# Row loads that wait for the first weights, pooling moved one head later, and casts of keys and values moved to GpSimd

**Profiler page.** How to read it: one execution, slowest core, us unless ns; L and a number is a source line. 1 busy time by engine, 2 the same in 40 slices (tenths; PEclk the granted TensorE clock), 3 DMA queues, 4 the chain that set the end, 5 groups by cost and what they waited for, 6 DMA issues and landing times.

```text
span 2197.9 us, 36680 instructions; the slowest of 8 cores (2178.7 to 2197.9 us)
## 1 busy us (share of the span) xinstructions
PE 1943.9 (88%) x11784; PEld 1011.9 (46%) x11784; DVE 984.0 (45%) x1909; ACT 1161.8 (53%) x1537; POOL 605.7 (28%) x894
## 2 busy tenths in 40 slices
PE   2699999999897799999779989999998886899998
PEld 1454454454443244454445545545555442444443
DVE  3455554554542311356635545464545423321226
ACT  3166667776776533213246666676766756211124
POOL 1243233222202223321033434334233122223210
PEclk9899999999999999999989999999999999999999
DMA  7903413512515256559543654437366344234217
GB/s 164 123 25 44 62 30 44 67 31 40 68 35 63 19 114 115 90 116 227 181 50 52 71 60 61 57 50 84 51 72 76 57 64 39 23 39 39 20 68 259
DMA packets 327600, 162.01 MB, mean 74 GB/s; under 512 B 240572, under 2 KB 312252, under 8 KB 327416
## 3 DMA queue, kind: packets, MB, share of 16 engines
q0 software_dynamic: 238208, 63.45, 30.8%
q1 hardware_dynamic: 89208, 96.22, 14.4%
HBM read 171.77 MB, written 51.30 MB: 101 GB/s over the span
## 4 chain that ended last, share of the span: by engine, by line
PE 73%; ACT 7%; DMA 6%; issue 6%; DVE 4%; POOL 2%; SPq 1%; DVEq 0%; ACTq 0%; POOLq 0%
PE psP L918 11%; PE psZ L1070 10%; PE psP L1070 8%; PE psP L929 8%; PE psZ L997 6%; PE psP L958 5%; PE psO L1053 5%; PE psZ L1010 5%; PE psZ L1026 5%; ACT AT L1148 4%; PE psO L1070 3%; DMA W<-w_in 2%; DVE acc L1283 2%; DMA y_p<-o 2%; PE psZ L1082 1%
## 5 line engine op out<-in xcount | busy, mean ns | idle before, releaser
L1148 ACT ACTIVATE AT<-psZ 128x1024 bf16<-128x1024 f32 (+3 forms) x344 | 304.6, 885 | 283.1 <-PE psZ L1026 255.3
L1283 DVE TENSOR_TENSOR acc<-acc,SP 128x512 bf16<-128x512 bf16 (+3 forms) x584 | 262.6, 450 | 411.4 <-ACT SP L1143 380.6
L918 PE MATMUL psP<-hT,W 128*128 128x512 bf16 (+1 forms) x1792 | 395.1, 356 | 28.4 <-DMA W<-w_in 10.7
L1136 ACT ACTIVATE E<-psZ 128x1024 f32<-128x1024 f32 (+3 forms) x344 | 304.1, 884 | 112.2 <-PE psZ L997 57.2
L1143 ACT ACTIVATE SP<-E 128x1024 bf16<-128x1024 f32 (+3 forms) x344 | 313.6, 912 | 0.2
L929 PE MATMUL psP<-W,hT 128*128 128x256 bf16 x2048 | 259.1, 274 | 5.2 <-DVE qT L1211 2.7
L1334 POOL DMA_DIRECT2D W<-w_in x128 | 114.0, 904 | 476.2 <-PE psP L918 279.9
L918 PEld LDWEIGHTS psP<-hT,W 128*128 128x128 bf16 x1792 | 158.1, 98 | 188.4 <-issue 38.9
L997 PE MATMUL psZ<-qT,kT 128*128 128x512 bf16 (+3 forms) x640 | 179.2, 351 | 62.0 <-ACT AT L1148 61.7
L929 PEld LDWEIGHTS psP<-W,hT 128*128 128x128 bf16 x2048 | 198.5, 98 | 58.5 <-issue 10.0
L1026 PE MATMUL psZ<-acc,negones 128*128 128x512 bf16 (+3 forms) x576 | 160.8, 345 | 50.7 <-DVE acc L1283 49.3
(11 more groups left out here) (156 smaller groups left out, 2568.9 us busy)
## 6 DMA issues: line engine op xcount, KB each, us to landing
W<-w_in POOLq DMA_DIRECT2D x128, 256.0 KB, 8.2
k_p<-kvst SPq DMA_DIRECT2D x128, 128.0 KB, 1.9
v_p<-kvst SPq DMA_DIRECT2D x128, 128.0 KB, 2.1
xt<-xp SPq DMA_DIRECT2D x32, 512.0 KB, 4.5
o<-xp SPq DMA_DIRECT2D x32, 512.0 KB, 5.9
y_p<-o SPq DMA_DIRECT2D x32, 512.0 KB, 5.1
xs<-xp SPq DMA_DIRECT2D x16, 512.0 KB, 15.0
cst<-ck POOLq DMA_DIRECT2D x32, 256.0 KB, 7.1
```

The source lines that it names most:

```text
L918: ins = e.matmul(ps[u.b][:, 0:p.wd], lhsT=W[p.u.slot][:, kc, col, :], rhs=hT[:, kc, p.t0:p.t0 + p.wd], start=kc == 0, stop=kc == KC - 1)
L1136: e.activation(out=E[i % 2][0:K, a:b], in_=psZ[z.b // 2][0:K, a:b], func=AF.Exp).then_inc(s_e, 1)
L1148: e.activation(out=ATb[0:K, a:b], in_=psZ[z.b // 2][0:K, a:b], func=AF.Exp).then_inc(free[z.b], 1)
L1283: e.tensor_tensor(out=un["out"][0:K, a0:a0 + n], in0=un["in"][0:K, a0:a0 + n], in1=sp[0:K, off:off + n], op=ALU.add).then_inc(s_acc, 1)
```

**Timings so far.**

| what | value |
|---|---|
| times of three runs | 2191.8, 2385.28, 2492.12 us |
| the profiled execution: its own time, and its span | 2199.41 us, 2197.9 us |
| busy share of the span: TensorE, VectorE, ScalarE, GpSimd | 88%, 45%, 53%, 28% |
| TensorE's share of the chain that ended last | 73% |
| first projection with the first weights (L918) starts | 41.20 us |
| first attention matmul (L997) starts | 108.69 us |
| TensorE busy from 0 to 55 us, and from 55 to 110 us | 15.96 us, 38.27 us |
| mean busy share of the DMA engines in these two stretches | 0.74, 1.00 |

**Task.**

```python
h = rmsnorm(x, norm_g)                     # x: 2048 rows of 1024 per stream
q, k, v, ga, u, gb, mg = split(h @ w_in)   # 8 x 1024 columns; k and v are outputs too
att = stick_breaking(q, k, v)              # 8 heads of 128, strictly causal
pb = multi_scale_pool(u, buf) @ w_pool * pool_scale  # 4 groups of 256, windows 2, 4, 8, 16
gate = sigmoid(mg)
m = gate[:, :D] * ((att * silu(ga)) @ w_br_a) + gate[:, D:] * ((pb * silu(gb)) @ w_br_b)
y = rmsnorm(x + m @ w_out, final_g)
# a sample stream of 64 rows runs over 4096 cached keys and values, and 15 cached pooling rows
```

**Change tried.** The first stream gets 11 row buffers for 8. Rows 4 and later are loaded only once the first weights (slot 0) have landed, and the cached pooling rows are read early. Slot 2's weights, loaded before behind row 11, are issued after the last projection of head 0, with the pooling matrices behind them. In the first stream the pooling halves and their gates move one head later. A weight load that follows the last u group of a slot is issued behind that group's pooling sum. hT of the first stream is copied out of PSUM by ScalarE instead of VectorE. VectorE's copy into kvst frees the PSUM bank at once; GpSimd casts ktokb and vtok from kvst and signals with a new semaphore, on which the transposes, attention's value matmuls and the second-next use of that kvst wait.

```diff
-NXS = 8
+NXS = 11
-HALVES = {0: [0], 1: [1], 2: [2], 3: [3], 4: [4], 5: [5], 6: [], 7: [6, 7]}
+HALVES = [{0: [], 1: [0], 2: [1], 3: [2], 4: [3], 5: [4], 6: [5], 7: [6, 7]},
+          {0: [0], 1: [1], 2: [2], 3: [3], 4: [4], 5: [5], 6: [], 7: [6, 7]}]
...
-                pieces = group("u", s, 0, u, tc, t0, wd, ("u", s, g, tc, j), last=end and j == 1, j=j, p=p)
+                pieces = group("u", s, 0, u, tc, t0, wd, ("u", s, g, tc, j), j=j, p=p)
...
                     add("pool", s=s, g=g, j=j, x=x)
+                    if end and j == 1:
+                        load_next(u.slot)
...
-            for k in range(1, NXS - 1):
-                plan_xin(s, order[k], 0)
+            for k in range(1, NXS):
+                plan_xin(s, order[k], 0, 0 if k < 4 else 64)
+                if k == 3:
+                    add("sload")
...
-                if k in (11, 14):
-                    load_next(2 if k == 11 else 1)
-                    plan[-1].x = dict(hn=k)
+                if k == 14:
+                    load_next(1)
+                    plan[-1].x = dict(hn=k, use=None)
...
-            add("scales")
             while gi < len(prj):
                 run_pieces(prj[gi])
                 gi += 1
+            load_next(2)
+            plan[-1].x = dict(hn=count["norm"], use=PU[(s, 0)].last)
+            add("scales")
...
                 elif p.kind == "kt":
-                    w.wait_ge(free[x["src"].b], x["src"].k + 1)
+                    w.wait_ge(s_kvb, x["src"])
...
+                elif p.kind == "norm_ev" and p.s == 0:
+                    u = p.use
+                    w.wait_ge(full[u.b], u.f)
+                    e.activation(out=hT[:, :, p.tt * 128:p.tt * 128 + p.rows], in_=pst3(u.b)[:, :, 0:p.rows],
+                                 func=AF.Copy).then_inc(free[u.b], 1)
...
                     w.wait_ge(s_kv[sl], 32 * (p.n // 2))
+                    w.wait_ge(s_kvb, x["kvb"])
                     w.wait_ge(full[u.b], u.f)
-                    e.tensor_copy(out=kvst[sl][:, :, :, :].rearrange("p j t c -> p t j c"), in_=pv)
-                    e.tensor_copy(out=vtok[p.h % 2][:, p.tt:p.tt + 2, :], in_=pv[:, :, 1, :])
-                    e.tensor_copy(out=ktokb[:, p.tt % 8:p.tt % 8 + 2, :], in_=pv[:, :, 0, :]).then_inc(free[u.b], 1)
+                    e.tensor_copy(out=kvst[sl][:, :, :, :].rearrange("p j t c -> p t j c"), in_=pv).then_inc(free[u.b], 1)
...
+                elif p.kind == "kv_ev":
+                    sl = p.n % 2
+                    w.wait_ge(free[p.use.b], p.use.k + 1)
+                    e.tensor_copy(out=ktokb[:, p.tt % 8:p.tt % 8 + 2, :], in_=kvst[sl][:, 0, :, :])
+                    e.tensor_copy(out=vtok[p.h % 2][:, p.tt:p.tt + 2, :], in_=kvst[sl][:, 1, :, :]).then_inc(s_kvb, 1)
...
                 elif p.kind == "xin":
...
+                    w.wait_ge(s_w[0], x["w0"])
```

More of the change, by code:

```diff
@@ L177, in build_nc @@
     cst = [alloc("cst%d" % i, [128, GS, 128], BF16) for i in range(NCU)]
-    spt = nc.alloc_sbuf_tensor_at("spt", [16, D], F32, offset=(part_d + 31) // 32 * 32)
     offs["at"] = region
@@ L200, in build_nc @@
     assert offs["at"] <= region
+    spt = nc.alloc_sbuf_tensor_at("spt", [16, D], F32, offset=gb_at + 8192)
     psZ = [nc.alloc_psum_tensor("psZ%d" % i, [128, 1024], F32) for i in range(2)]
@@ L298, in build_nc, with plan_xin @@
     x_read = [(0, 0)] * (NXS + NXL)
-    def plan_xin(s, tt, mt):
+    def plan_xin(s, tt, mt, w0=0):
         b = tick("xfirst") % NXS if s == 0 else NXS + tick("xlate") % NXL
@@ L304, in plan_xin @@
         xin_q.append(add("xin", s=s, tt=tt, n=b, rows=128 if tt < TT else DS,
-                         x=dict(fill=x_fill[b], mt=mt, sq=x_read[b][0], hn=x_read[b][1], pod=count.get("pout", 0))))
+                         x=dict(fill=x_fill[b], mt=mt, sq=x_read[b][0], hn=x_read[b][1], w0=w0, pod=count.get("pout", 0))))
     def plan_stats(s, tt):
@@ L337, in build_nc @@
     ready = {}
+    kvb_at = {}
     def group(kind, s, h, u, tc, t0, wd, key, last=False, j=0, **kw):
@@ L355, in evac @@
         def evac():
-            add(kind + "_ev", s=s, h=h, tc=tc, t0=t0, wd=wd, j=j, n=tick("kv") if kind == "skv" else 0, use=hold["use"], x=dict(kw))
+            n = tick("kv") if kind == "skv" else 0
+            add(kind + "_ev", s=s, h=h, tc=tc, t0=t0, wd=wd, j=j, n=n, use=hold["use"], x=dict(kw, kvb=kvb_at.get(n - 2, 0)))
             ready[key] = hold["use"]
@@ L377, in evac @@
             n = tick("kv")
-            add("kv_ev", s=s, h=h, tt=2 * t2, n=n, use=hold["use"])
-            ready[("v", s, h, t2)] = hold["use"]
-        return [("pe", 0.87, half(0)), ("pe", 0.87, half(1)), ("ev", 1.55, evac)]
+            add("kv_ev", s=s, h=h, tt=2 * t2, n=n, use=hold["use"], x=dict(kvb=kvb_at.get(n - 2, 0)))
+            ready[("v", s, h, t2)] = kvb_at[n] = tick("kvb") + 1
+        return [("pe", 0.87, half(0)), ("pe", 0.87, half(1)), ("ev", 0.7, evac)]
     def kt_group(s, h, g):
@@ L432, in pool_groups, with pool @@
             for j in range(2):
-                pieces = group("u", s, 0, u, tc, t0, wd, ("u", s, g, tc, j), last=end and j == 1, j=j, p=p)
-                def pool(p=p, j=j):
+                pieces = group("u", s, 0, u, tc, t0, wd, ("u", s, g, tc, j), j=j, p=p)
+                def pool(p=p, j=j, end=end):
                     x = dict(p, u=ready[("u", s, g, p["tc"], j)], lev=count.get("lev", 0), nfix=count.get("fix", 0),
@@ L487, in lump @@
         silu_done[(s, h)] = tick("silu") + 1
-        for half in HALVES[h]:
+        for half in HALVES[min(s, 1)][h]:
             for f in gate_groups(s, half):
@@ L580, in head_extras @@
             gr = proj_groups(s, h + 1) if h + 1 < NH else []
-            bg = [pool_groups(s, half) for half in HALVES[h]]
+            bg = [pool_groups(s, half) for half in HALVES[min(s, 1)][h]]
             flat = []
@@ L810, in build_nc @@
             for k in range(len(order)):
-                if k + NXS - 1 < len(order):
-                    plan_xin(s, order[k + NXS - 1], 0)
                 if k + 1 < len(order):
                     plan_stats(s, order[k + 1])
+                if k + NXS < len(order):
+                    plan_xin(s, order[k + NXS], 0)
                 plan_turn()
-                if k in (11, 14):
-                    load_next(2 if k == 11 else 1)
-                    plan[-1].x = dict(hn=k)
+                if k == 14:
+                    load_next(1)
+                    plan[-1].x = dict(hn=k, use=None)
                 while gi < len(prj) and gi < (k - 3) * len(prj) / 16:
@@ L825, in build_nc @@
                 gi += 1
+            load_next(2)
+            plan[-1].x = dict(hn=count["norm"], use=PU[(s, 0)].last)
+            add("scales")
+            for half in range(2):
+                add("spool", half=half, use=pj_bank())
         else:
@@ L829, in build_nc @@
                 run_pieces(it)
-        if s == LAST:
-            for half in range(2):
-                add("spool", half=half, use=pj_bank(), x=dict(hn=count["norm"]))
         plan_attention(s)
@@ L856, in build_nc @@
         s_spt = sem("spt_in")
+        s_kvb = sem("kv_bf16")
         s_kv = [sem("kv%d_out" % i) for i in range(2)]
@@ L1042, in tensor @@
                             if x["kind"] == "p":
-                                u = ready[("v", s, h, kb // 2)]
-                                w.wait_ge(free[u.b], u.k + 1)
+                                w.wait_ge(s_kvb, ready[("v", s, h, kb // 2)])
                                 v_ap = vtok[h % 2][:, kb, :]
@@ L1204, in vector @@
                                            op0=ALU.mult, op1=ALU.mult).then_inc(s_hn, 1)
-                elif p.kind == "norm_ev":
+                elif p.kind == "norm_ev" and p.s > 0:
                     w.wait_ge(full[u.b], u.f)
@@ L1332, in gpsimd @@
                         w.wait_ge(s_hn, x["hn"])
+                        if x["use"] is not None:
+                            w.wait_ge(full[x["use"].b], x["use"].f)
                     for j, (src, c0) in enumerate(p.u.src):
@@ L1429, in sync @@
                     e.dma_start(out=g_bc[:], in_=norm_g.partition_broadcast(128)).then_inc(s_g, 16)
-                elif p.kind == "spool" and p.half == 0:
-                    w.wait_ge(s_hn, x["hn"])
+                elif p.kind == "sload":
                     e.dma_start(out=spt[0:POOLBUF, :], in_=spool).then_inc(s_spt, 16)
```

**Effect.** New time over old: 0.9961, so close to no change.

| kernel | median of its runs, us | ratio to the kernel before | 95% interval |
|---|---|---|---|
| before | 2194.33 | 1 | |
| changed | 2186.38 | 0.9961 | 0.9952 to 0.9971 |

The change made the kernel 0.4% faster, by about 8 us. Some executions have one die slowed; the ratios leave them out, the medians do not.

What follows compares the result with a forecast made beforehand. The prediction took TensorE to bound the kernel, with most gain before attention: 8 (weights) + 9 (rows) + 8 (last cast) + 7 (casts) = 32 us off 2191.8, so 2160 us, range 2120 to 2200 us, 8 times in 10.

Steps and rivals of the forecast that it cites:

- strongest way to the other side: GpSimd's in-order queue: 32 key transposes per two streams wait about 3 us, 96 us lost, about 2256 us; slower by over 2%: 0.09.
- beside a share of 28%: GpSimd: 256 more casts, each below its 1060 ns sum, fit beside its 28% busy share; no cost counted.
- The first weights, 8 us: Before attention: with fewer row loads in flight, weights land well before 41 us; 8 of 10.7 us won.
- the row waits, 9 us: Before attention: 9 of the 18.7 us TensorE waits for rows after the first are won.
- so projections start while rows still arrive: Before attention: early weights let projections begin during row loads; credited 8 us on weights and 9 on rows.
- The last cast, 8 us: End of first stage: slot 2's load leaves the stretch where stores were caught among weight loads; 8 of 10.2 us won.
- The gates, no gain: Ahead of attention: 8.77 us of gate matmuls only move to a later head, where TensorE is nearly full; no gain.
- The casts in the steady state, 7 us: Steady state: VectorE loses 53.2 and 53.1 us of casts; 7 us of these 106 credited to TensorE.
- wait less: Steady state: banks come free 0.8 us sooner in 128 groups, attention's sums wait less behind VectorE's casts; within the 7 us.
- the forecast's 32 us: Whole kernel: total predicted gain, 8 + 9 + 8 + 7 us, off the shortest time before, 2191.8 us.

**Why the prediction was wrong.**

It said 2160 us, 1.5% faster; the kernel took 2186.4 us, 0.4% faster. The direction was right, the size was not.

- **The main cause: a gain of about 30 us was there, and the order of GpSimd's work gave back some 21 of it.** The step that failed is the one that put GpSimd's side at nothing because the casts fit "beside a share of 28%". With the weight issue put back ahead of the last pooling sum and the first zeroing of attention's sums put ahead of the postponed weights, the otherwise unaltered change took 2165.5 us, a ratio of 0.9861. Of the 20.9 us between that and 2186.4, the weight issue behind the sums makes 16.7 (2182.2 to 2165.5 us, that edit alone) and the late zeroing 4.2 (2186.4 to 2182.2; this part is not clear of the noise). The prediction's sum had no term for either. Its strongest way to the other side did name casts behind a sum or an issue, but priced only the waits of the key transposes, 32 of 3 us. In the changed kernel these were 15 stops, 9.8 us in all. The other prices were waits for zeroed sums (57.2 us on the mean of the cores, 45.8 with both edits) and for weights that landed late, and matmuls at half clock around some of the stops: in the two attention stretches of one core the early issue saved 7.2 us of TensorE's idle time and 5.9 us of its busy time for the same matmuls.
- **The first weights, 8 us, and the row waits, 9 us.** The weights came 13 us earlier on the mean of the cores (25.3 against 38.3), as the mechanism said. But row 4 had been made to wait for them, and the plan puts its transposes ahead of the first projection, so the projection came only 4.4 us earlier (33.9 against 38.3). The step "so projections start while rows still arrive" brought a third of that: the gate itself held the row that the projection stands behind. The wait for weights became a wait for a row. Weights and rows behind the first together held TensorE for 28.5 us before and 21.5 us after, so 7 us were won where 17 were counted.
- **The last cast, 8 us.** The wait went, as predicted, but the 10.2 us were those of the slowest core; the mean of the cores was 5.6 us before and 0.2 after. That it was slot 2's load that had to leave is not shown: with the casts alone moved, and that load in its old place, the wait was 0.3 us on the mean. All in all the first stage shrank by 16.3 us on the mean of the cores (94.5 to 78.2) where the prediction counted 25.
- **The gates, no gain.** With the GpSimd order mended, the first stream's seven heads took 566.4 us, against 564.5 before: moving a pooling half with its gates one head later, together with the casts in these heads, costs and brings almost nothing, as predicted.
- **The casts in the steady state, 7 us.** Wrong place. With the casts alone moved the kernel took 2185.1 us (0.9967), but that came from the first stage (94.5 to 83.1 us on the mean of the cores), where VectorE held up rows and key transposes. In the heads the casts brought nothing: seven heads went from 564.5 to 568.0 us in the first stream and from 665.6 to 661.9 in the second. The step that failed is that attention's sums would "wait less" behind VectorE: TensorE's waits for them were 50.6 us before and 50.4 with the casts moved.
- **A term that was missing: the pooling rows.** TensorE waited 12.0 us for them ahead of the second stream. Read early, that wait vanished; with this part alone the kernel took 2182.0 us (0.9945), more than the whole change brought. The prediction looked only at the first 175 us and at whole-kernel groups, while this wait is the fifth largest in TensorE's list.

The means of the cores close the sum. From the kernel before to the change with GpSimd's order mended, the first stage won 15.9 us and the second stream's heads 15.4, of which the pooling rows alone make 13.6; the first stream's heads lost 1.9 and the rest won 1.1: 30.5 us. The order as it was gave back 13.3 us in the first stream's heads and 8.1 in the second's. That the mended change comes close to the forecast's 32 us is luck: the first stage brought 16 of 25, the casts in the heads none of 7, and the pooling rows made up for them.

What stays open: why the early zeroing moved the end by less than it shortened the first stream's heads; the effect of the early issue without the early zeroing; and what the gate on the rows, the postponed weights, ScalarE's copies of hT and the later pooling halves bring one by one. None of these was run alone.

**What to carry to other kernels.**

Before moving work to an engine that is 28% busy, list what else stands in that engine's order and who waits for its small steps: here a 0.5 us zeroing behind a 4.7 us sum and 3.55 us of issues stopped the bound engine for 3.4 us, and for 1.5 us with the issues ahead of the sum. An issue belongs where its engine would wait anyway (here ahead of a long sum rather than behind it, worth 16.7 us), and a gate on a load must not hold the row that the gated-for work is planned behind. And read the whole list of the bound engine's waits once: one 12 us wait far from the change's main stage was the largest gain of any part that was run alone.

The Trainium skill, in "DMA: Bandwidth & Descriptors", section "SWDGE vs HWDGE vs iDMA", says that a transfer that casts can only be issued from GpSimd. The weights here are cast from f32 to bf16 on the way, so by that page their issue cannot leave GpSimd's order, and only its place there is free; no run here tried another engine.

**What was not expected of the hardware.**

The four issues of one slot hold GpSimd for 3.55 us (0.90 us each), while the data lands 6.9 us after an issue in the median of the changed kernel. The Trainium skill, in "Perfetto Trace Analysis", section "DMA Instruction — SWDGE (GPSIMD)", says that the profiled end of such an instruction is when its descriptors are written, not when the data has moved; this trace agrees.

Stops of TensorE cost more than their length here. At 1280 to 1295 us of the changed kernel, around stops of 2.4 and 4.4 us, the granted clock read 0.66, 0.50 and 0.50; where the same work runs with the weights issued ahead of the sum it read 1.00. Over both attention stretches of one core the late issue brought 7.2 us of idle time, and the same matmuls took 5.9 us more busy time besides.
